# A hybrid decoder step on one core: first expert's rows gathered without the last tiles, loop heads aligned, weights issued without a wait

## The chip, the cores and the metric

The kernel runs on one core of a Trainium2 chip. The metric is the device time of one execution in microseconds. The engines of the core work in parallel: TensorE (PE, its weight loads PEld), VectorE (DVE), ScalarE (ACT), GpSimd (POOL) and SyncE (SP, which here only issues DMAs). They meet at semaphores.

## What is computed

A step of a decoder with one layer, for 1024 prompt tokens and 64 sample tokens of 1024 features, everything in float32. Its core:

```python
h = rmsnorm(x, norm1_g); proj = h @ w_in
uv = gelu(proj[..., :1024]); u = uv[..., :512]; v = layernorm(uv[..., 512:])
p = proj[..., 1024:]
ya = chunk_spatial_gate(u, v, a_ws, a_bs)      # u * (tril(W_s) @ v + b) in chunks of 128
yb = multiscale_pool(p, ...)                   # windows 2/4/8/16, then a map per group
x = x + concat([ya, yb]) @ w_out
h2 = rmsnorm(x, norm2_g)
eidx, gates = hier_route(h2, ...)              # one of 4 groups, then 2 of its 8 experts
x = x + moe_ffn(h2, eidx, gates, w1, w3, w2)   # out = (silu(h @ w1) * (h @ w3)) @ w2 of 32 experts
y = rmsnorm(x, normf_g)
```

The outputs are y for prompt and sample, the last 15 rows of p for each, and v of the sample.

## The kernel before

**Tile stage.** The 1088 tokens are nine tiles, eight of 128 and a half tile of 64 (the samples). `pipeline` (L350) runs steps 0 to 10; steps 2 to 6 are a hardware loop (L353). In step i each engine treats tile i (`cur`), finishes tile i-1 (`prev`), ranks tile i-2 (`pprev`) and normalizes tile i+1 (`nxt`). On TensorE a step is: ranks, projections v (L1249), p and u (L1258), gating products (L1274), transposes of the next input (L1199 with `xn`), the maps of the pooled features (L1308, into bank 6 of PSUM), transposes of the previous h2 (L1199, `xn2`), first half of the output columns (L1326), logits (L1334), second half (L1342). VectorE makes `hT` from the transposes (L842) after it has made the gated half of `yT` (L1010, L1014), then scales the maps into the other half (L1031). In step 7 sixteen rows of p are turned (L1280) and copied out of bank 4 by ScalarE (L726).

**Routing.** `place` computes for each token two slots in `slot_table` in HBM, and GpSimd writes token and pair number there by two indirect DMAs for a tile (`place_tile`, L561). ScalarE reads the table twice: the entries of the first expert (L752, once tiles 0 to 7 are written, signalled by `first_in`), then the whole table (`spread` L760, `tabs` L763, once the half tile is written too, `table_late`). GpSimd gathers the first expert's rows of h2 from HBM (L574, `rows_in[0]`), the other experts' from `spread`. Of the half tile, the first expert's rows come from no gather: its h2 (`xq`) is multiplied by a one-hot matrix (`pick`, L887 and L1406) and added to the transposed gathered rows (L1401) in PSUM.

**Experts.** `triples` (L343) runs the 32 experts in blocks of three (`block_triple`): first one block of three, then a hardware loop of six passes (L346, 96, 80 and 64 token slots), one of three passes (80, 80, 64) and a last pair. For a block TensorE does 256 up projections (L1372, four chunks of weights), the transposes of the next block's rows (8, L1199), and 16 down projections (L1393, two chunks). A chunk is 1 MB; there are 18 buffers for chunks, three blocks. SP loads a chunk when `used` says that its buffer has been read (L470 by way of `load_weights`). Before the loop it issues the last six missing chunks (6 to 9, 16, 17): for these it waits for `rows_in[0]`, so that they do not start before the first gather has landed (L483).

## Time and profile before

| | us |
|---|---|
| median of 3 runs | 975.38 (974.15 to 977.6) |
| the profiled execution | 981.15 |
| its span, first to last instruction | 979.4 |
| PE busy | 888.5 |
| DVE, ACT, POOL busy | 280.8, 100.9, 155.3 |
| first expert's up projections begin | 397.39 |
| last down projections end | 943.6 |

The sum of the prediction is made in the profiled execution. It is 5.8 us above the median; what lies around the span is 1.75 us. A row of the timeline gives start, duration, engine, line, operation, what it writes and reads, the number of merged instructions, and in brackets the idle time of the engine before it with what ended it; "issue" means that the profile shows nothing that was waited for.

### The profile page before, as it was taken

Reading aid. Unit: us, or ns where it says so; the run is one execution under the profiler, and the core shown is the slowest. Engines: PE = TensorE matmul, PEld = TensorE weight load, DVE = VectorE, ACT = ScalarE, POOL = GpSimd, SP = SyncE. Lnnn points to the kernel's source line nnn. Section 1 sums busy time; section 2 is a strip of 40 time slices with the busy share of each in tenths; the row PEclk is TensorE's granted clock in tenths of the full one; section 3 lists DMA queues with packets and bytes.
Section 4 is the critical chain, followed back from the end, with each engine's and each line's share of the span. In section 5 each row is a group of like instructions: output and inputs, shape, how many; then the busy total and the mean of one; then the engine's idle time right before and its main releaser. Section 6 shows DMA issues by size and latency. Waiting matters only on the chain. (4 is left out here: it accounts for less than half of the span.)

```text
span 979.4 us, 28026 instructions
## 1 busy us (share of the span) xinstructions
PE 888.5 (91%) x12186; PEld 641.1 (65%) x12186; DVE 280.8 (29%) x838; ACT 100.9 (10%) x158; POOL 155.3 (16%) x262
## 2 busy tenths in 40 slices
PE   4899999999999994999999899997999999999940
PEld 2766848667585762778677576776676767777630
DVE  2544555645556355330101001010010101010106
ACT  0110100101001011010010000000101010101014
POOL 1000100000000002122131302221221322222110
PEclk9999999999999996899999899999999999999985
DMA  9770210201011047999999999999999999999628
GB/s 336 260 271 1 88 39 4 86 0 43 21 64 44 3 140 274 398 400 377 370 399 396 395 370 378 409 389 406 359 396 403 392 407 392 406 395 405 249 68 321
DMA packets 57407, 258.42 MB, mean 264 GB/s; under 512 B 10633, under 2 KB 11713, under 8 KB 40436
## 3 DMA queue, kind: packets, MB, share of 16 engines
q1 hardware_dynamic: 47436, 237.98, 60.9%
q0 software_dynamic: 9264, 19.36, 8.0%
q8 instruction: 56, 0.92, 0.4%
q10 hardware_dynamic: 640, 0.07, 0.1%
q14 instruction: 11, 0.09, 0.0%
HBM read 240.33 MB, written 25.04 MB: 271 GB/s over the span
## 5 line engine op out<-in xcount | busy, mean ns | idle before, releaser
L1372 PEld LDWEIGHTS ps<-hT,big 128*64 128x64 f32 x8192 | 300.1, 139 | 47.1 <-issue 44.7
L1372 PE MATMUL ps<-hT,big 128*64 128x80 f32 (+2 forms) x8192 | 309.8, 236 | 18.2 <-issue 15.1
L1393 PE MATMUL ps<-big,poolT 128*80 128x512 f32 (+2 forms) x512 | 191.2, 594 | 0.6 <-issue 0.6
L1146 DVE TENSOR_TENSOR poolT<-u,ps 128x320 f32<-128x320 f32 (+2 forms) x32 | 15.6, 486 | 427.1 <-PE ps L1372 427.1
L1393 PEld LDWEIGHTS ps<-big,poolT 128*80 128x80 f32 (+2 forms) x512 | 64.5, 150 | 103.1 <-issue 102.0
L1258 PEld LDWEIGHTS ps<-hT,big 128*64 128x64 f32 x2048 | 111.6, 137 | 6.1 <-issue 6.1
L1258 PE MATMUL ps<-hT,big 128*64 128x128 f32 x2048 | 113.6, 273 | 0.0
L584 POOL DMA_INDIRECT x_rows<-xn,sidx x22 | 32.7, 1487 | 278.1 <-ACT xn L782 268.3
L561 POOL DMA_INDIRECT slot_table<-ids,dest x18 | 18.8, 1042 | 300.6 <-DVE dest L899 297.5
L1249 PE MATMUL ps<-big,hT 128*128 128x512 f32 x128 | 58.9, 611 | 4.2 <-DMA big<-in_w_in 2.8
L1326 PE MATMUL ps<-big 128*128 128x512 f32 x128 | 56.4, 593 | 2.1 <-DVE big L1031 2.1
L1342 PE MATMUL ps<-big 128*128 128x512 f32 x128 | 57.0, 598 | 0.0
L782 ACT ACTIVATE xn<-ps,gslot 80x1024 f32<-80x1024 f32 (+1 forms) x21 | 23.3, 1110 | 260.1 <-PE ps L1393 247.8
L1249 PEld LDWEIGHTS ps<-big,hT 128*128 128x128 f32 x128 | 24.3, 195 | 33.4 <-issue 26.7
L1326 PEld LDWEIGHTS ps<-big 128*128 128x128 f32 x128 | 23.7, 190 | 29.2 <-issue 29.0
L1342 PEld LDWEIGHTS ps<-big 128*128 128x128 f32 x128 | 23.7, 190 | 27.6 <-issue 27.3
L1199 PE MATMUL ps<-ident,xn 128*128 128x128 f32 (+1 forms) x144 | 20.5, 289 | 18.6 <-DVE xn L836 8.3
L1063 DVE TENSOR_TENSOR hT<-ps,g2t 128x768 f32<-128x768 f32 (+1 forms) x32 | 28.0, 875 | 27.6 <-PE ps L1199 18.8
L579 POOL DMA_INDIRECT gslot<-gate_rows,pidx x32 | 32.2, 1007 | 21.1 <-POOL sidx L630 13.3
L1199 PEld LDWEIGHTS ps<-ident,xn 128*128 128x128 f32 (+1 forms) x144 | 18.0, 194 | 20.0 <-issue 15.2
L584 POOL DMA_INDIRECT x_rows<-bands,sidx x10 | 14.6, 1460 | 92.6 <-DVE bands L1153 79.4
L703 ACT ACTIVATE xn<-big 128x1024 f32 (+2 forms) x9 | 9.5, 1057 | 171.9 <-DVE big L969 171.9
(202 smaller groups left out, 564.8 us busy)
## 6 DMA issues: line engine op xcount, KB each, us to landing
big<-in_exp_w SPq DMA_DIRECT2D x192, 1024.0 KB, 11.1
big<-in_w_in SPq DMA_DIRECT2D x4, 1536.0 KB, 12.7
big<-in_w_out SPq DMA_DIRECT2D x2, 2048.0 KB, 16.3
x_rows<-big SPq DMA_DIRECT2D x8, 512.0 KB
h_rows<-xn SPq DMA_DIRECT2D x8, 512.0 KB, 2.9
big<-x_rows SPq DMA_DIRECT2D x8, 512.0 KB, 6.9
out_y_prompt<-big SPq DMA_DIRECT2D x8, 512.0 KB, 2.8
big<-in_x_prompt SPq DMA_DIRECT2D x1, 3072.0 KB, 11.2
```

Source lines behind the costliest of these rows:

```text
L561: pool.indirect_dma_start(slot_table, bass.IndirectOffsetOnAxis(ap=dest[0:m, j, c:c + 1], axis=0), ids[0:m, j, c, :], None, bounds_check=N ...
L579: pool.indirect_dma_start(dst, None, gate_rows, bass.IndirectOffsetOnAxis(ap=idx.bitcast(U32), axis=0), bounds_check=last_pair, oob_is_err ...
L584: pool.indirect_dma_start(x3_rows, bass.IndirectOffsetOnAxis(ap=idx.bitcast(U32), axis=0), src, None, bounds_check=last_row, oob_is_err=Tr ...
L782: act.activation(ys[s][0:m, :], ps[0:m, 5:7, :].rearrange("p a n -> p (a n)"), ACT.Copy, scale=gslot[s][0:m, 0:1]).then_inc(y_ready, 1)
L1063: dve.tensor_tensor(xT[:, :, 0:ways * i].rearrange("p k (w i) -> p k w i", i=i), wide.rearrange("p k (i w) -> p k w i", w=WAYS)[:, :, 0:wa ...
L1199: last = pe.transpose(ps[:, bank + c // 4, (c % 4) * P:(c % 4) * P + m], xs[:, c, :], ident[0:m, 0:m])
L1249: last = pe.matmul(ps[:, 2, :], hT[:, k, :], win[:, k, AW:2 * AW], start=(k == 0), stop=(k == KD - 1))
L1258: last = pe.matmul(ps[c * NS:(c + 1) * NS, bank, j * P:(j + 1) * P], win[:, k, at:at + NS], hT[:, k, :], start=(k == 0), stop=(k == KD - 1 ...
L1326: last = pe.matmul(ps[0:m, 6, :], yT[:, k, 0:m], wout[:, k, 0:512], start=(k == 0), stop=(k == KD - 1))
L1342: last = pe.matmul(ps[0:m, 7, :], yT[:, k, 0:m], wout[:, k, 512:D], start=(k == 0), stop=(k == KD - 1))
L1372: last = pe.matmul(out[c * w:(c + 1) * w, j, 0:m], up_weights(n)[:, k, j * P + c * w:j * P + (c + 1) * w], xT[:, 4 * half + k, 0:m], start ...
L1393: last = pe.matmul(ps[first:first + m, 5 + cols, :], hhT[:, 2 * half + k, 0:m], down_weights(n)[:, k, cols * 512:(cols + 1) * 512], start= ...
```

## The change

- On TensorE each of the two expert loops gets its head aligned to 256 instruction slots (`addr_align`).
- The transposes of the next input move between the projections p and u, and `take_hT` on VectorE behind `pool_tile`. The maps of a full tile go to bank 4 instead of 6, and the first four output products no longer wait for `ybT_ready`; in step 7 the maps wait for `rows_copied`.
- The first table is read after tiles 0 to 6 (ScalarE, in step 8, ahead of u's GELU), and the first expert's gather covers those seven tiles only. Tile 7 gets a one-hot matrix (`pick7`) and a copy of its h2 (`xq7`, in `bands`); `first_rows` does the transposes of the gathered rows and tile 7's products in step 10, ahead of the ranks of the half tile. Its table writes come behind the gather on GpSimd and count as late ones.
- SP no longer waits for `rows_in[0]`: the six chunks are issued as soon as the output products are done and the outputs have landed.

Left out below are the constant, registers, the changed counts of the semaphore `table_late` (now 64), that tile 7's store of h2 counts for `h2_late`, the place where `first_rows` is called (ahead of the ranks in step 10), and VectorE's wait before it overwrites the half tile's `xn2`, which is the same as ScalarE's.

```diff
--- before.py
+++ after.py
...
@@ -192,7 +193,9 @@
         turn_int = routing[:, 3, 0:NE].bitcast(I32)
         turn_row = sb("turn_row", [P, NE])
         slot_row, slot_int, pick = routing[:, 0, :], routing[:, 1, :].bitcast(I32), routing[:, 2, :]
+        pick7 = routing[:, 1, :]
         xq = junk.rearrange("t (k p) -> t k p", k=KD)
+        xq7 = bands.rearrange("t (k p) -> t k p", k=KD)
         filler = xg[0][:, 0:NE * REG * 2 // P].bitcast(I32)
 
 
@@ -343,6 +346,8 @@
 
             block_triple(0, (CAP,) * SETS)
             for lo, hi, caps_of in CLASSES:
+                if eng is nc.tensor:
+                    eng.addr_align(FETCH_BLOCK)
                 with eng.Fori(lo, hi) as h:
                     block_triple(h, caps_of)
             block_triple(FINAL, FINAL_CAPS)
...
@@ -479,7 +484,6 @@
                     sp.wait_ge(used, before if isinstance(h, int) else sp.to_reg(before))
                     load_chunk(turn[s], n)
 
-            sp.wait_ge(rows_in[0], 16)
             sp.wait_ge(out_b, NT)
             for n in range(CH, 10):
                 load_chunk(FIRST + 1, n)
...
@@ -587,10 +592,14 @@
 
             pool.wait_ge(filled, FILLED)
             pool.wait_ge(first_in, 16 * WAYS)
-            pool.wait_ge(h2_stored, 16 * LAST)
-            gather(xg[0][:, :], first_tab[:, 0:1], rows_in[0])
+            pool.wait_ge(h2_stored, 16 * (LAST - 1))
+            pool.indirect_dma_start(
+                xg[0][:, :], None, h2_rows[0:(LAST - 1) * P, :],
+                bass.IndirectOffsetOnAxis(ap=first_tab[:, 0:1].bitcast(U32), axis=0),
+                bounds_check=last_early, oob_is_err=False).then_inc(rows_in[0], 16)
+            place_tile(LAST - 1, P, table_late)
             place_tile(LAST, NS, table_late)
-            pool.wait_ge(h2_late, 16)
+            pool.wait_ge(h2_late, 16 * 2)
 
             def expert_of(h, s):
 
...
@@ -699,7 +708,11 @@
                     act.wait_ge(x2_ready, i)
                     reached(act, rs2, i - 1)
                     reached(act, x2T_done, i - 1)
-                    reached(act, h2_stored, 16 * (i - 1))
+                    if prev == "sample":
+                        act.wait_ge(h2_late, 16)
+                        act.wait_ge(xq_made, 1)
+                    else:
+                        reached(act, h2_stored, 16 * (i - 1))
                     act.activation(xn2[0:m, :], xres[0:m, i - 1, :], ACT.Square,
                                    accum_out=ss2[0:m, 0:1]).then_inc(sq2, 1)
                 if nxt:
@@ -725,6 +738,11 @@
                         act.wait_ge(rows_turned, 1)
                         act.activation(xg[1][0:HALO, 0:AW], ps[0:HALO, 4, :], ACT.Copy).then_inc(rows_copied, 1)
                     if cur == "sample":
+                        act.wait_ge(table_stored, 16 * 2 * (LAST - 1))
+                        for w in range(WAYS):
+                            act.dma_start(first_tab[w:P:WAYS, :],
+                                          slot_table.rearrange("(r e) c -> r e c", e=NE)[w * P // WAYS:(w + 1) * P // WAYS, FIRST, :])\
+                                .then_inc(first_in, 16)
                         act.wait_ge(proj_u, i + 1)
                         act.wait_ge(yaT_ready, i)
                         take(u, 3, cur, ACT.Gelu).then_inc(u_gelu, 1)
@@ -739,6 +757,8 @@
                         act.activation(yT[:, 0:HEADS, 0:m],
                                        ps[:, 5, :].rearrange("p (k n) -> p k n", n=P)[:, :, 0:m],
                                        ACT.Copy).then_inc(yaT_ready, 1)
+                        act.wait_ge(x2n_ready, LAST)
+                        act.activation(xq7, xn2.rearrange("t (p k) -> t k p", k=KD), ACT.Copy).then_inc(xq_made, 1)
 
             act.wait_ge(in_x0, 16)
             square1(0, P, xres[:, 0, :])
@@ -747,15 +767,10 @@
 
             act.wait_ge(x2n_ready, NT)
             act.activation(xq[0:NS, :, :], xn2[0:NS, :].rearrange("t (p k) -> t k p", k=KD), ACT.Copy).then_inc(xq_made, 1)
-            act.wait_ge(table_stored, 16 * 2 * LAST)
-            for w in range(WAYS):
-                act.dma_start(first_tab[w:P:WAYS, :],
-                              slot_table.rearrange("(r e) c -> r e c", e=NE)[w * P // WAYS:(w + 1) * P // WAYS, FIRST, :])\
-                    .then_inc(first_in, 16)
             act.wait_ge(dest_ready, NT)
             act.activation(rd[:, :, :], rd[:, :, :], ACT.Exp).then_inc(gate_exp, 1)
             act.activation(vd[:, :], vd[:, :], ACT.Exp).then_inc(gate_exp, 1)
-            act.wait_ge(table_late, 16 * 2)
+            act.wait_ge(table_late, 16 * 4)
             for w in range(WAYS):
                 act.dma_start(spread[w:P:WAYS, :, :].rearrange("p e c -> p (e c)"),
                               slot_table.rearrange("(r e) c -> r (e c)", e=NE)[w * P // WAYS:(w + 1) * P // WAYS, :])\
@@ -882,9 +897,9 @@
                 dve.scalar_tensor_tensor(rs[0:m, :], ps[0:m, 5, 0:NE], float(NE), base[0:m, :], ALU.mult, ALU.add)\
                     .then_inc(r2_step, 1)
                 dve.wait_ge(r2_step, 4 * i + 1)
-                if m == NS:
+                if m == NS or isinstance(i, int) and i == LAST - 1:
                     dve.wait_ge(slot_row_made, 1)
-                    dve.tensor_scalar(pick[0:m, :], slot_row[0:m, :], rs[0:m, FIRST:FIRST + 1], mk[0:m, FIRST:FIRST + 1],
+                    dve.tensor_scalar((pick if m == NS else pick7)[0:m, :], slot_row[0:m, :], rs[0:m, FIRST:FIRST + 1], mk[0:m, FIRST:FIRST + 1],
                                       ALU.is_equal, ALU.mult).then_inc(pick_made, 1)
                 dve.scalar_tensor_tensor(base[:, :], ps[:, 5, NE:2 * NE], float(NE), base[:, :], ALU.mult, ALU.add)\
                     .then_inc(rank_taken, 1)
...
@@ -1006,6 +1025,8 @@
                     dve.wait_ge(share_step, 7)
                 if cur and cur != "sample":
                     pool_tile(i, cur == "first")
+                    if nxt:
+                        take_hT(i + 1, m_of(nxt))
                     dve.wait_ge(z_done, i + 1)
                     dve.tensor_tensor(ya[:, :], ps[:, 5, :], bias.rearrange("p h n -> p (h n)"), ALU.add).then_inc(z_biased, 1)
                     dve.wait_ge(z_biased, i + 1)
@@ -1022,14 +1043,12 @@
                         last = dve.scalar_tensor_tensor(ya[0:m, c], ps[0:m, 5, c], bst_s[0:m, h:h + 1],
                                                         u[0:m, c], ALU.add, ALU.mult)
                     last.then_inc(ya_ready, 1)
-                if nxt:
-                    take_hT(i + 1, m_of(nxt))
                 if cur:
                     m = m_of(cur)
                     dve.wait_ge(yb_done, i + 1)
                     reached(dve, out_b, i)
                     dve.tensor_tensor(yT[:, HEADS:KD, 0:m],
-                                      ps[:, 6, :].rearrange("p (g n) -> p g n", n=P)[:, :, 0:m],
+                                      ps[:, 6 if cur == "sample" else 4, :].rearrange("p (g n) -> p g n", n=P)[:, :, 0:m],
                                       bsc[:, :].unsqueeze(2).to_broadcast([P, GROUPS, m]), ALU.mult)\
                         .then_inc(ybT_ready, 1)
                 if prev:
...
@@ -1250,6 +1271,10 @@
                                              start=(k == 0), stop=(k == KD - 1))
                         last.then_inc(proj_v, 1)
                         for bank, part, free, done in ((4, 2, p_copied, proj_p), (3, 0, u_gelu, proj_u)):
+                            if bank == 3 and nxt:
+                                pe.wait_ge(xn_ready, i + 2)
+                                reached(pe, h2T_ready, i - 1)
+                                turn(xn, m_of(nxt), xT_done)
                             reached(pe, free, i)
                             for j in range(AW // P):
                                 for k in range(KD):
@@ -1291,10 +1316,6 @@
                                                      src[0:kk, g * P + c * w:g * P + (c + 1) * w], bnd[0:kk, g, 0:m],
                                                      start=(n == 0), stop=(n == 1), skip_group_check=True)
                         last.then_inc(pooled, 1)
-                if nxt:
-                    pe.wait_ge(xn_ready, i + 2)
-                    reached(pe, h2T_ready, i - 1)
-                    turn(xn, m_of(nxt), xT_done)
                 if cur:
                     m = m_of(cur)
                     if cur == "sample":
@@ -1302,10 +1323,13 @@
                         turn(ya, m, yaT_done, HEADS, 5, whole=True)
                     pe.wait_ge(poolT_ready, i + 1)
                     reached(pe, x2a_ready, i)
+                    maps = 6 if cur == "sample" else 4
+                    if isinstance(i, int) and i == LAST - 1:
+                        pe.wait_ge(rows_copied, 1)
                     w = P // SPLIT if cur == "sample" else P
                     for g in range(GROUPS):
                         for c in range(P // w):
-                            last = pe.matmul(ps[c * w:(c + 1) * w, 6, g * P:g * P + m], bw[:, g, c * w:(c + 1) * w],
+                            last = pe.matmul(ps[c * w:(c + 1) * w, maps, g * P:g * P + m], bw[:, g, c * w:(c + 1) * w],
                                              poolT[:, g, 0:m], start=True, stop=True, skip_group_check=True)
                     last.then_inc(yb_done, 1)
                 if prev:
@@ -1318,11 +1342,13 @@
                     if isinstance(i, int) and i == 0:
                         pe.wait_ge(in_wout, 32)
                     pe.wait_ge(yaT_ready, i + 1)
-                    pe.wait_ge(ybT_ready, i + 1)
                     if cur == "sample":
+                        pe.wait_ge(ybT_ready, i + 1)
                         half_tile_output(range(2))
                     else:
                         for k in range(KD):
+                            if k == HEADS:
+                                pe.wait_ge(ybT_ready, i + 1)
                             last = pe.matmul(ps[0:m, 6, :], yT[:, k, 0:m], wout[:, k, 0:512],
                                              start=(k == 0), stop=(k == KD - 1))
                         last.then_inc(out_a, 1)
@@ -1342,6 +1368,19 @@
                         last = pe.matmul(ps[0:m, 7, :], yT[:, k, 0:m], wout[:, k, 512:D],
                                          start=(k == 0), stop=(k == KD - 1))
                     last.then_inc(out_b, 1)
+
+            def first_rows():
+
+                pe.wait_ge(rows_in[0], 16)
+                xs = xg[0].rearrange("t (p k) -> t k p", k=KD)
+                for c in range(KD):
+                    pe.matmul(ps[:, c // 4, (c % 4) * P:(c % 4 + 1) * P], xs[:, c, :], ident[:, :], is_transpose=True,
+                              start=(c % 4 == 0), stop=False, skip_group_check=True)
+                pe.wait_ge(xq_made, 1)
+                pe.wait_ge(pick_made, 1)
+                for c in range(KD):
+                    pe.matmul(ps[:, c // 4, (c % 4) * P:(c % 4 + 1) * P], xq7[:, c, :], pick7[:, :],
+                              start=False, stop=False, skip_group_check=True)
 
             pe.wait_ge(in_first, 32)
             pe.wait_ge(xn_ready, 1)
@@ -1395,13 +1434,8 @@
                                                  start=(half + k == 0), stop=(half + k == 2), skip_group_check=True)
                         last.then_inc(used, 1)
 
-            pe.wait_ge(rows_in[0], 16)
-            xs = xg[0].rearrange("t (p k) -> t k p", k=KD)
-            for c in range(KD):
-                pe.matmul(ps[:, c // 4, (c % 4) * P:(c % 4 + 1) * P], xs[:, c, :], ident[:, :], is_transpose=True,
-                          start=(c % 4 == 0), stop=False, skip_group_check=True)
-            pe.wait_ge(xq_made, 1)
-            pe.wait_ge(pick_made, 1)
+            pe.wait_ge(xq_made, 2)
+            pe.wait_ge(pick_made, 2)
             for c in range(KD):
                 last = pe.matmul(ps[:, c // 4, (c % 4) * P:(c % 4 + 1) * P], xq[0:NS, c, :], pick[0:NS, :],
                                  start=False, stop=True, skip_group_check=True)
```

TensorE, the loop of the tile stage from the gating products on, before:

```order
L1274 MATMUL ps<-done_early,v 128x128 [waits rank_taken,v_ready]
L1274 MATMUL ps<-done_early,v 128x128 x3
L1295 REGISTER_ALU
L1199 MATMUL ps<-ident,xn 128x128 [waits h2T_ready,xn_ready]
L1199 MATMUL ps<-ident,xn 128x128 x7
L1308 MATMUL ps<-poolT,done_early 128x128 [waits x2a_ready,poolT_ready]
L1308 MATMUL ps<-poolT,done_early 128x128 x3
L1199 MATMUL ps<-ident,xn 128x128 [waits hT_ready,x2n_ready]
L1199 MATMUL ps<-ident,xn 128x128 x7
L1326 MATMUL ps<-big 128x512 [waits ybT_ready,yaT_ready]
L1326 MATMUL ps<-big 128x512 x7
```

and now, from the transposes between p and u on:

```order
L1218 MATMUL ps<-ident,xn 128x128 x7
L1283 MATMUL ps<-hT,big 64x128 [waits u_gelu]
L1283 MATMUL ps<-hT,big 64x128 x63
L1299 MATMUL ps<-done_early,v 128x128 [waits rank_taken,v_ready]
L1299 MATMUL ps<-done_early,v 128x128 x3
L1332 MATMUL ps<-poolT,done_early 128x128 [waits x2a_ready,poolT_ready]
L1332 MATMUL ps<-poolT,done_early 128x128 x3
L1218 MATMUL ps<-ident,xn 128x128 [waits hT_ready,x2n_ready]
L1218 MATMUL ps<-ident,xn 128x128 x7
L1352 MATMUL ps<-big 128x512 [waits yaT_ready]
L1352 MATMUL ps<-big 128x512 x3
L1352 MATMUL ps<-big 128x512 [waits ybT_ready]
```

The transposes of `xn` stand between p and u, and the output products are in two parts with a wait each.

TensorE between the tile stage and the first expert (`xg` gathered rows, `routing` the one-hot, `junk` the half tile's h2, `bands` tile 7's), before:

```order
L1334 MATMUL ps<-rw,done_early 64x36 [waits h2T_ready]
L1334 MATMUL ps<-rw,done_early 64x36 x7
L1234 MATMUL ps<-mk,tri 64x32 [waits mk_ready]
L1235 MATMUL ps<-mk,ones 128x32
L1401 MATMUL ps<-ident,xg 128x128 [waits rows_in0]
L1401 MATMUL ps<-ident,xg 128x128 x7
L1406 MATMUL ps<-routing,junk 128x128 [waits pick_made,xq_made]
L1406 MATMUL ps<-routing,junk 128x128 x7
L1372 MATMUL ps<-hT,big 64x96 [waits chunk_in0,xgT_ready]
L1372 MATMUL ps<-hT,big 64x96 x31
```

and now:

```order
L1360 MATMUL ps<-rw,done_early 64x36 [waits h2T_ready]
L1360 MATMUL ps<-rw,done_early 64x36 x7
L1377 MATMUL ps<-ident,xg 128x128 [waits rows_in0]
L1377 MATMUL ps<-ident,xg 128x128 x7
L1382 MATMUL ps<-routing,bands 128x128 [waits pick_made,xq_made]
L1382 MATMUL ps<-routing,bands 128x128 x7
L1255 MATMUL ps<-mk,tri 64x32 [waits mk_ready]
L1256 MATMUL ps<-mk,ones 128x32
L1440 MATMUL ps<-routing,junk 128x128 [waits pick_made,xq_made]
L1440 MATMUL ps<-routing,junk 128x128 x7
L1411 MATMUL ps<-hT,big 64x96 [waits chunk_in0,xgT_ready]
```

Gathered rows and tile 7's products have moved ahead of the ranks; only the half tile's products stay behind them.

ScalarE in step 8, the half tile (`oidx` is the first table), before:

```order
L689 ACTIVATE big<-ps 64x256 [waits v_ready,proj_v]
L690 ACTIVATE big<-ps 64x256
L689 ACTIVATE u<-ps 64x256 [waits yaT_ready,proj_u]
L690 ACTIVATE u<-ps 64x256
L689 ACTIVATE big<-ps 64x256 [waits halo_ready,proj_p]
L690 ACTIVATE big<-ps 64x256
L735 ACTIVATE poolT<-ps 128x4x64 [waits pooled]
L739 ACTIVATE big<-ps 128x4x64 [waits yaT_done]
L703 ACTIVATE xn,ss<-big 64x1024 [waits x2T_done,h2_stored,rs2,x2_ready]
```

and now:

```order
L743 DMA oidx<-slot_table 32x2 [waits table_stored]
L743 DMA oidx<-slot_table 32x2 x3
L698 ACTIVATE u<-ps 64x256 [waits yaT_ready,proj_u]
L699 ACTIVATE u<-ps 64x256
L698 ACTIVATE big<-ps 64x256 [waits halo_ready,proj_p]
L699 ACTIVATE big<-ps 64x256
L753 ACTIVATE poolT<-ps 128x4x64 [waits pooled]
L757 ACTIVATE big<-ps 128x4x64 [waits yaT_done]
L761 ACTIVATE bands<-xn 128x1024 [waits x2n_ready]
L716 ACTIVATE xn,ss<-big 64x1024 [waits h2_late,x2T_done,xq_made,rs2,x2_ready]
```

The reads of the first table came behind all of this and now stand in the middle, behind a wait for tile 6's table writes; the copy of tile 7's h2 is new.

## Rows read from the trace of the kernel before

**Rows 1.** The page, busy time by engine.
```profile
PE 888.5 (91%) x12186; PEld 641.1 (65%) x12186; DVE 280.8 (29%) x838; ACT 100.9 (10%) x158; POOL 155.3 (16%) x262
```

**Rows 2.** Timeline of TensorE in the expert loops, in order of time.
```profile
505.98 10.73 PE L1372 MATMUL ps<-hT,big 128*64 128x96 f32 x256
...
559.08 4.10 PE L1372 MATMUL ps<-hT,big 128*64 128x96 f32 x47 [3.97 <-issue]
564.58 10.30 PE L1372 MATMUL ps<-hT,big 128*64 128x96 f32 x209 [1.41 <-issue]
...
609.61 0.34 PE L1372 MATMUL ps<-hT,big 128*64 128x64 f32 x4 [1.18 <-issue]
...
614.45 10.73 PE L1372 MATMUL ps<-hT,big 128*64 128x96 f32 x256
...
666.26 3.76 PE L1372 MATMUL ps<-hT,big 128*64 128x96 f32 x47 [2.72 <-issue]
...
720.73 10.73 PE L1372 MATMUL ps<-hT,big 128*64 128x96 f32 x256
...
769.72 9.48 PE L1372 MATMUL ps<-hT,big 128*64 128x80 f32 x256
...
818.37 9.22 PE L1372 MATMUL ps<-hT,big 128*64 128x80 f32 x256
...
865.87 9.20 PE L1372 MATMUL ps<-hT,big 128*64 128x80 f32 x256
```

**Rows 3.** Busy us by engine, granted clock (PEclk), DMA share, GB/s.
```profile
560.00:565.00 5.00, 3.59 (x45) 3.31 (x44) 0.00 (x0) 0.00 (x0) 1.78 (x4) 0.50 1.03 361
```

**Rows 4.** DMA queues: packets, MB, share; from 554.40 to 614.45, then 865.87 to 913.29.
```profile
q8 instruction: 9, 0.15, 1.1%
...
q1 hardware_dynamic: 3060, 17.28, 88.5%
```

**Rows 5.** SP's line L470, 540 to 570 us: nanoseconds min/median/max.
```profile
L470 SPq MOVE big<-in_exp_w x9: 29/29/88, 541.9 to 569.7; - x9
```

**Rows 6.** Timeline of step 4 of the tile loop.
```profile
205.41 1.22 DVE L842 TENSOR_TENSOR hT<-ps,g1t 128x1024 f32<-128x1024 f32 x1
...
206.77 1.14 PE L1199 MATMUL ps<-ident,xn 128*128 128x128 f32 x8 [0.96 <-DVE hT L842]
```

**Rows 7.** Timeline of step 7, ScalarE.
```profile
329.27 0.59 ACT L726 ACTIVATE xg<-ps 16x512 f32<-16x512 f32 x1 [1.52 <-PE ps L1280]
```

**Rows 8.** Timeline between the tile stage and the second expert, all engines.
```profile
376.31 1.16 POOL L561 DMA_INDIRECT slot_table<-ids,dest  x1 [0.30 <-issue]
...
382.45 2.49 ACTq L752 DMA_DIRECT2D oidx<-slot_table  x4
...
385.12 0.42 PE L1234 MATMUL ps<-mk,tri 64*64 64x32 f32 x2 [4.61 <-DVE mk L873]
...
387.08 1.05 POOL L574 DMA_INDIRECT xg<-h_rows,oidx  x1 [9.62 <-issue]
...
389.67 0.92 POOL L561 DMA_INDIRECT slot_table<-ids,dest  x1 [0.30 <-issue]
...
390.65 1.97 PE L1401 MATMUL ps<-ident,xg 128*128 128x128 f32 x8 [4.55 <-DMA xg<-h_rows,oidx]
...
391.72 2.65 ACTq L760 DMA_DIRECT2D spread<-slot_table  x4
...
392.56 3.78 PE L1406 MATMUL ps<-routing,junk 64*128 64x128 f32 x16
...
397.39 4.30 PE L1372 MATMUL ps<-hT,big 128*64 128x96 f32 x64 [1.05 <-DVE hT L1063]
...
402.37 1.04 POOL L574 DMA_INDIRECT xg<-h_rows,gidx  x1 [0.79 <-POOL gidx L609]
...
410.44 1.16 PE L1199 MATMUL ps<-ident,xg 128*128 128x128 f32 x8 [0.42 <-DMA xg<-h_rows,gidx]
```

16 lines of the change are left out of this document (12 added, 4 removed).

## The prediction

> **What bounds the kernel now.** I read the page first: the tensor engine is counted busy for 888.5 of 979.4 us, and every weight load has one matmul [rows 1]. So what counts is where that engine stands still, and the views to read are its own timeline and, at each hole, who ended it. The expert stage (397 us to 944 us) comes first, since it is the longest. Its two loops begin a pass at the rows with 256 (or, after a stall, 47) up projections [rows 2]. From one pass to the next the first loop takes 53.10 us (505.98 to 559.08), 55.37, 51.81, 54.47, and then 48.99 us (720.73 to 769.72); the second loop takes 48.65 and 47.50 us. The work of a pass of the first loop is always the same, so 48.99 us is what it costs and the rest is loss. The reader is to see three things in the rows: holes of 3.97 and 2.72 us ahead of a pass; a hole of 1.41 us behind its first 47 matmuls and one of 1.18 us ahead of its last four; and that after the first hole 47 matmuls took 4.10 us (87 ns each) where 256 take 10.73 us (42 ns each), with a granted clock of 0.50 from 560 to 565 us [rows 3], the lower of TensorE's two levels (1.2 of 2.4 GHz). Nobody is named as releaser ("issue"), so no other engine is waited for. The DMA view gives the releaser: in the pass with the holes the instruction queue moved nine packets, 0.15 MB, that is 16 KB each [rows 4]. The two passes next to it have no row of that queue at all, nor have the second and third pass of the second loop. The third pass and the fifth fetch their code anew; the others don't.
>
> **Alignment of the loops.** A pass has 3 x (256 + 8 + 16) matmuls and as many weight loads, 1680 instructions. The stall behind 47 pairs lies 94 instructions from the head, the one ahead of the last four matmuls at about 1630 [rows 2]: 94 + 6 x 256. So a 16 KB packet is 256 instructions, the head now lies 162 instructions into its block, and the body touches eight blocks (94, six whole ones, some 55). The second loop has as many instructions and begins where the first ends, 55 to 65 into a block: 60 + 1680 touches seven, and it isn't fetched again. With the head at the start of a block the first loop needs 6.6 blocks, so seven, like the second one now. I take it that it then behaves like the second: the four passes 505.98 to 720.73 cost 4 x 48.99 = 195.96 us and not 214.75. **Gain 18.8 us.** The second loop has its seven blocks either way. Price: up to 255 empty instructions ahead of each head; for the second loop 7 x 256 - 1683 = 109. No row shows an empty instruction; a register move takes 29 ns [rows 5], so 3.2 us, up to 7.4 us for 255, and the engine still has the last down projection queued (between 610 and 614.45 us in pass three, rows 2). Between 0 and 5 us for both heads, and I take 0.5, since most of it lies under queued matmuls. **Net 18.3 us.**
>
> The Trainium skill (Advanced Engine Details and Errata, section ISA Cache) says that the cache is 128 KB on TensorE in lines of 16 KB or 256 instructions, which is eight lines. The trace agrees with the 256, and by eight lines even the present body would only just fit, with none left for the line behind it. The same section says "Only 2 cache lines!". By that a body of seven lines would be fetched in every pass, aligning would bring nothing, and the sum would be 18 us smaller; the passes of the second loop without an instruction packet speak against it.
>
> **Tile stage.** Now the transposes of the next input stand behind the gating products, the vector engine turns them into hT only from 205.41 us, and the next transposes wait for that: 0.96 us [rows 6]. With the transposes between the two projections, hT is made while the gating products and the maps run, and the output products need only half of yT at first, so the 1.1 us in which the maps are scaled is hidden behind those products and the transposes. The hole stands once in each of six tiles (1 to 6), so 6 x 0.96 = 5.8 us go. What is late next in such a tile is yaT: add and multiply after hT end some 1.4 us behind it, and maps and transposes (2.2 us) cover that. In tile 7 the maps now go to bank 4 and wait until ScalarE has copied 16 rows out of it; the copy (0.59 us, [rows 7]) lay under transposes until now: 0.8 us lost with its two semaphores. In the last half tile ScalarE issues four reads of the first table, 2.5 us long, ahead of u's GELU, and waits for tile 6's table writes. Writes took 2.1 us to land on a quiet DMA (389.67 to 391.72) and at most 6.1 us beside weights (376.31 to 382.45) [rows 8]. They now start some 7 us ahead of the last copy of that tile, so between 0 and 2 us; I take 0, since the weights there come later. **Gain 5.0 us.**
>
> **Hand-over to the experts.** Before: ranks of the last half tile at 385.12, gathered rows land at 390.65, one-hot products 392.56 to 396.34, first expert 397.39 [rows 8]. Now the gather and tile 7's products come earlier, behind the logits: transposes 1.9 us and products 3.78 us, together 5.7 us in a hole of 4.6 us, so the ranks start 1.1 us later; the second one-hot on the vector engine adds 0.35 us. From ranks to one-hot 1.6 us, products 3.8, hT 1.05: 385.12 + 1.45 + 1.6 + 3.8 + 1.05 = 393.0. **The first expert starts 4.4 us earlier, but this isn't yet a gain**, for the next wait is nearly tight: the second expert's rows are waited for at 410.44 us, with the engine idle for 0.42 us. Behind that stands a chain: table writes (389.67), landing, read of the whole table (391.72), gather (402.37), landing [rows 8]. The table writes come 1.4 us later (391.1). Before, they flew alone, since SP held the weights until the first gather had landed; now six chunks (6 MB) are issued some 13 us earlier and are in flight. Landing 2.1 to 6.1 us later: 393.2 to 397.2. From the table read's issue to the gather's issue 10.65 us beside weights; the small first table took 4.6 us up to its gather on a quiet DMA (382.45 to 387.08), with the index copy 5.7. The gather itself 8.1 us beside weights (402.37 to 410.44) or 3.6 alone (387.08 to 390.65). Ends: 402.5 and 416.0. The engine itself comes to this point at about 405.5. The early chunks are done at about 395 and the next ones are issued only at about 401, so the read falls into a quiet stretch and the gather into a busy one: 396 + 5.7 + 8.1 = 409.8. I take **0**, with 4.4 us won and 5.6 us lost as ends. A hole of 4 us there can also bring the lower clock, as the hole of 3.97 us did: 256 up projections took 14.4 us instead of 10.7 (rows 2), up to 4 us more.
>
> **Sum.** 18.3 + 5.0 + 0 = 23.3 us. The profiled execution took 981.15 us (span 979.4), so 957.8; the median of the runs shown is 975.38, and by it the time is **952.1 us**.
>
> **Rivals.** *Weights become the bound.* In the last full pass the weight queue moved 17.28 MB in 47.42 us [rows 4]: 2.88 us for a chunk, 17.3 us for an expert, at a DMA that is full. The engine would want one each 16.3 us in the first loop and 15.8 us in the second. It lives on three experts of buffers, some 50 us less 8 us of latency; 18 x 1.0 + 9 x 1.5 = 31 us are used up, so about 10 us are left and nothing waits. At 3.0 us for a chunk it would be 18 x 1.7 + 9 x 2.2 = 50 us, a wait of 8 us: 960 us. For it: the queue is full already. Against: with its six chunks issued earlier it starts ahead. Chance 0.2. *The second table read is late*: the long end above with a clock loss, 952.1 + 5.6 + 4 = 961.7 us. Chance 0.12. *Aligning does nothing* (the refetch has another cause than the eighth block): 952.1 + 18.3 = 970.4 us. Against it speaks only that the second loop is clean. Chance 0.08. *Slower:* seven blocks with the head on a boundary don't stay either, and every back edge fetches. The odd passes cost (53.10 + 55.37) - 2 x 48.99 = 10.5 us each time; five back edges of the first loop and two of the second give 73.5 us where 18.8 are paid now: 975.38 + 54.7 - 5.0, about 1025 us. It decides from the point where fewer than eight blocks stay. The clean second loop speaks against it. Chance 0.04. *Quick hand-over*, 4.4 us better than the sum, 948 us: 0.1. My forecast itself, within 3 us: 0.46.
>
> **How the numbers follow.** The range takes in both ends of the hand-over, the pads and the waiting weights: 942 to 966 us; left out are the idle alignment and the slower case, and what I can't see. About 0.3% (2.9 us) is what a measurement of this kernel tells from no change. Only the slower case ends above it, 0.04; within it falls a piece of the idle alignment together with a late table, 0.03; faster 0.93.
>
> **What would show it.** Right: passes of about 49.0 us throughout the first loop, no instruction packets in its passes two to six, no hole of 2 us ahead of a pass, tiles of 40.4 us without the 0.96 us; a first expert at about 393 less 5 us and a hole of some 4 us ahead of the second expert's transposes. Wrong: instruction packets in passes three and five, holes that a weight chunk ends after 800 us, or a hole of over 8 us at the second expert.

## The result: 963.5 us

The changed kernel takes **963.5 us** (median; 962.97 to 964.93), the kernel before 974.76 us (973.2 to 977.6) beside it. The ratio is 0.9884, interval 0.9858 to 0.9909: 11.3 us less, where 23.3 us less were forecast. The time lies in the range and the direction is right; half of the gain is missing. The profiled execution took 963.73 us, its span is 961.9.

The page of the changed kernel, beside [rows 1] (busy time by engine) and [rows 4] (the instruction queue: packets, MB, share; over the span it moved 56 packets before):

```profile
PE 879.2 (91%) x12202; PEld 634.1 (66%) x12202; DVE 280.4 (29%) x839; ACT 102.8 (11%) x159; POOL 155.2 (16%) x262
...
q8 instruction: 39, 0.64, 0.3%
```

TensorE's timeline at a pass of the first loop that was the refetching one in [rows 2], then at the entry of the second loop and in its first pass (start, duration, idle time before it):

```profile
508.94 10.73 PE L1411 MATMUL ps<-hT,big 128*64 128x96 f32 x256
...
556.72 3.47 PE L1411 MATMUL ps<-hT,big 128*64 128x96 f32 x80
...
744.30 3.65 PE L1432 MATMUL ps<-big,poolT 128*64 128x512 f32 x16
752.08 10.78 PE L1411 MATMUL ps<-hT,big 128*64 128x80 f32 x254 [4.12 <-issue]
764.41 0.35 PE L1411 MATMUL ps<-hT,big 128*64 128x80 f32 x2 [1.55 <-issue]
...
781.32 1.19 PE L1411 MATMUL ps<-hT,big 128*64 128x80 f32 x28 [0.56 <-issue]
...
797.84 1.79 PE L1411 MATMUL ps<-hT,big 128*64 128x64 f32 x53 [1.28 <-issue]
```

The pass takes 47.78 us (508.94 to 556.72), has no stall behind its 47th pair, and the instruction queue is silent from the second to the sixth pass. But the second loop starts behind 4.12 us in which TensorE stands still and no engine is named. The granted clock from 750 to 755 us is 0.71, between the lower level (0.50) and full speed.

All engines between the half tile and the second expert, beside [rows 8]:

```profile
380.00 1.97 PE L1377 MATMUL ps<-ident,xg 128*128 128x128 f32 x8
...
381.77 2.75 PE L1382 MATMUL ps<-routing,bands 128*128 128x128 f32 x16
...
384.67 0.30 PE L1255 MATMUL ps<-mk,tri 64*64 64x32 f32 x2 [0.16 <-DVE mk L888]
...
388.84 0.91 POOL L566 DMA_INDIRECT slot_table<-ids,dest  x1 [0.30 <-issue]
...
389.12 2.86 PE L1411 MATMUL ps<-hT,big 128*64 128x96 f32 x64 [1.05 <-DVE hT L1082]
...
394.50 3.06 ACTq L775 DMA_DIRECT2D spread<-slot_table  x4
...
405.06 1.07 POOL L579 DMA_INDIRECT xg<-h_rows,gidx  x1 [0.79 <-POOL gidx L618]
...
409.89 1.97 PE L1218 MATMUL ps<-ident,xg 128*128 128x128 f32 x8 [9.69 <-DMA xg<-h_rows,gidx]
...
411.65 8.28 PE L1432 MATMUL ps<-big,poolT 128*96 128x512 f32 x16
```

The first expert starts at 389.12 and not at 397.39 us, 8.3 us earlier. Then TensorE waits 9.69 us for the second expert's rows, which come at 409.89 where they came at 410.44. All of what was won is lost (the fourth expert starts at 457.20, before at 455.74), and the granted clock falls to 0.50 from 405 to 410 us: the down projection takes 8.28 us and not the 7.03 us that it takes at the full clock.

### The profile page after: what moved, and what is told of

Read it like the earlier page. It is cut to its first block and busy times, and to the rows that moved or that the text cites. A ratio compares the mean times of both kernels' runs of the same rounds, so it can differ in the third digit from the quotient of the medians.

```text
span 961.9 us, 28224 instructions
## 1 busy us (share of the span) xinstructions
PE 879.2 (91%) x12202; PEld 634.1 (66%) x12202; DVE 280.4 (29%) x839; ACT 102.8 (11%) x159; POOL 155.2 (16%) x262
## 5 line engine op out<-in xcount | busy, mean ns | idle before, releaser
L1411 PEld LDWEIGHTS ps<-hT,big 128*64 128x64 f32 x8192 | 290.0, 138 | 36.5 <-issue 35.2
L1411 PE MATMUL ps<-hT,big 128*64 128x80 f32 (+2 forms) x8192 | 295.1, 234 | 12.6 <-issue 11.5
L1283 PEld LDWEIGHTS ps<-hT,big 128*64 128x64 f32 x2048 | 111.5, 137 | 7.0 <-issue 6.1
L797 ACT ACTIVATE xn<-ps,gslot 80x1024 f32<-80x1024 f32 (+1 forms) x21 | 23.3, 1110 | 270.6 <-PE ps L1432 270.6
L1218 PE MATMUL ps<-ident,xg 128*128 128x128 f32 x168 | 25.2, 295 | 9.7 <-DMA xg<-h_rows,gidx 9.7
## 6 DMA issues: line engine op xcount, KB each, us to landing
big<-in_x_prompt SPq DMA_DIRECT2D x1, 3072.0 KB, 11.3
```

What stands on the lines that cost most here:

```text
L797: act.activation(ys[s][0:m, :], ps[0:m, 5:7, :].rearrange("p a n -> p (a n)"), ACT.Copy, scale=gslot[s][0:m, 0:1]).then_inc(y_ready, 1)
L1218: last = pe.transpose(ps[:, bank + c // 4, (c % 4) * P:(c % 4) * P + m], xs[:, c, :], ident[0:m, 0:m])
L1283: last = pe.matmul(ps[c * NS:(c + 1) * NS, bank, j * P:(j + 1) * P], win[:, k, at:at + NS], hT[:, k, :], start=(k == 0), stop=(k == KD - 1 ...
L1411: last = pe.matmul(out[c * w:(c + 1) * w, j, 0:m], up_weights(n)[:, k, j * P + c * w:j * P + (c + 1) * w], xT[:, 4 * half + k, 0:m], start ...
```

## The experiments

One table holds what the timelines of all kernels give, so that each experiment can be read by stage (us, worked out from starts and ends of matmuls). *Tiles*: from the ranks of tile 0 to those of the half tile. *Hand-over*: from there to the start of the fourth expert, where the first loop begins. *Loops*: from there to the end of the last down projection. What lies ahead is 97 to 102 us, what lies behind 35.2 to 36.7. *Slack* is how long the fourth weight chunk of the last expert but one had landed before it was used.

| kernel | tiles | hand-over | loops | slack | median |
|---|---|---|---|---|---|
| before (profiled) | 286.55 | 70.62 | 487.86 | – | – |
| b_again | 286.53 | 70.60 | 478.27 | 13.4 | 973.28 |
| b_align | 286.53 | 72.40 | 468.33 | 5.0 | 965.96 |
| b_align_one | 286.52 | 70.96 | 472.79 | 6.3 | 967.25 |
| b_align_tiles | 283.82 | 72.39 | 467.97 | 3.7 | 959.85 |
| b_align_tiles_free | 283.82 | 78.77 | 468.71 | 4.5 | 969.47 |
| b_align_tiles_branch | 283.81 | 71.39 | 466.85 | 0.04 | 957.96 |
| changed kernel | 286.57 | 72.53 | 468.87 | 4.9 | 963.50 |
| a_no_align | 286.73 | 72.99 | 521.72 | 20.0 | 1021.35 |
| a_read_later | 284.09 | 73.73 | 468.01 | 4.7 | 961.91 |
| a_hold | 286.48 | 68.92 | 471.67 | 0.04 | 962.90 |
| a_hold_rows | 289.83 | 60.98 | 482.76 | 0.04 | 966.02 |
| a_hold_table | 286.60 | 69.37 | 468.22 | 2.6 | 961.97 |
| a_branch | 286.46 | 72.47 | 466.49 | 0.04 | 961.64 |
| a_branch_later | 285.40 | 72.98 | 466.53 | 0.04 | 960.11 |
| a_hold_table_best | 284.28 | 69.38 | 467.45 | 0.04 | 957.07 |
| a_offset | 286.96 | 78.11 | 467.56 | 0.04 | 971.05 |
| a_branch_light | 287.20 | 72.59 | 537.46 | 0.04 | 1041.58 |

The stages are those of one profiled execution each. How far such a stage moves by itself is seen in b_align and b_align_one, whose code is the same up to the second loop: their first ranks come at 102.16 and 100.31 us, their hand-over differs by 1.4 us. A single difference of that size in these columns isn't a finding; the steps of the tile loop and the clean passes agree within 0.1 us in kernels of the same order, but for the profiled execution of before.

### Alignment alone, one loop alone, all but alignment

The line goes into the kernel before, for both loops (b_align) or for the first (b_align_one); or it is taken out of the changed kernel (a_no_align). b_again is the kernel before once more.

```
             for lo, hi, caps_of in CLASSES:
+                if eng is nc.tensor:              # b_align_one: and lo == 1
+                    eng.addr_align(FETCH_BLOCK)
```

> The kernel before with nothing but both expert loop heads aligned. Theory A (the alignment gives its 18 us, the profiled execution of before was some 6 us worse than the usual one, so against the median only 12 to 13 us of it show): 962 to 964 us by the median, ratio 0.987; passes of the first loop 47.8 us, an entry stall of some 4 us at the second loop. Theory B (the alignment gives less than the profile shows and the hand-over eats nothing): 968 us or more. If the tile stage and the hand-over together are worth about nothing, this kernel is as fast as the changed one (963.5).

> Only the first loop's head is aligned. By the eight-block reading the second loop's head then lies about 150 instructions into its block and its body touches eight blocks: its third pass is fetched anew, with a hole of 2.5 to 4 us ahead of it and packets of the instruction queue in it, 5 to 11 us slower than b_align. Rival (a loop suffers for another reason than the count of blocks, such as its length): second loop clean as in the kernel before, and this kernel 2 to 4 us faster than b_align, since it has no padding and no entry stall there.

> The changed kernel without the alignment. The new instructions ahead of the first loop move its head from 162 to about 210 in its block, still eight blocks: passes three and five refetched. Theory A: 974 to 976 us, that is all of the gain goes and the other parts are worth about nothing (minus 2 to plus 1 us). Theory B (the other parts bring the 5 us of the tile stage): 969 to 970 us.

> The kernel before once more, for a second trace of it. Theory A: its first loop loses clearly less than the 20 us of the first trace (313.98 us for six passes, against six times 47.8 = 287), because the holes at the refetched passes and the lower clock behind them vary: six passes in about 307 us, time about 975. Rival: the passes are the same within 1 us and the 6 us lie in another place (the weights' or inputs' landing).

Measured: b_align 965.96 us, ratio 0.9912 (0.9894 to 0.993). b_align_one 967.25, 0.9924 (0.9908 to 0.9941). a_no_align **1021.35**, 1.0501 (1.0469 to 1.0534). In b_align_one the second loop has no hole at its entry, but its third pass now refetches: 54.33 us, holes of 3.83 us ahead of it and 2.78 us behind its 47th pair. That is the pattern of [rows 2], moved to the other loop: by the same count its head lies 162 instructions into a block and its body touches eight. In a_no_align the first loop's head moved, since the code ahead of it grew, and its timeline reads:

```profile
512.48 2.83 PE L1409 MATMUL ps<-hT,big 128*64 128x96 f32 x32 [4.41 <-issue]
517.72 10.74 PE L1409 MATMUL ps<-hT,big 128*64 128x96 f32 x224 [2.42 <-issue]
...
562.30 0.80 PE L1409 MATMUL ps<-hT,big 128*64 128x64 f32 x19 [1.47 <-issue]
```

The second hole stands behind 32 pairs, 64 instructions: the head is 192 into its block, again eight blocks. Now every pass from the second to the sixth refetches (nine packets in each of passes two to five, seven in the sixth; 56.2 to 60.6 us a pass), not every second one. So eight blocks is what costs, and how much depends on where in the block the head lies; why, the runs don't tell. Neither theory had this: without the line the rest of the change would have made the kernel 47 us slower.

b_again has its holes in the same places as [rows 2] and the same 56 packets, but its clean pass takes 47.77 us and its loops 478.27. In the profiled execution of before a clean pass took 48.99 us and the loops 487.86; its refetched passes are 2.2 us longer (the second) and 0.4 us shorter (the third) than those of b_again. That execution took 981.15 us as a whole, where the median is 975.38.

### What the padding costs

a_branch lets TensorE jump over the empty instructions. a_offset puts the first head at slot 96, so that the first loop needs some 160 empty instructions and the second some 13 instead of 109.

```
-                    eng.addr_align(FETCH_BLOCK)
+                    eng.addr_align(FETCH_BLOCK, max_nops=0)                 # a_branch
+                    eng.addr_align(FETCH_BLOCK, offset=96 if lo == 1 else 0) # a_offset
```

> The changed kernel with the same alignment, but the padding ahead of a head is branched over instead of executed. Theory P (the hole of 4.12 us ahead of the second loop is the time of some 109 empty instructions, 70 ns each, less what is queued): the hole goes, with it a stretch at the lower clock, 958 to 960 us. Rival Q (the hole is the fetch of the block that the head now begins): the hole stays between 3 and 5 us and the time within 0.3% of 963.5 us.

> The changed kernel, but the first loop's head is put 96 slots behind a block boundary rather than on one. Its body of 1683 or so instructions still ends in the seventh block (96 + 1683 is under 7 x 256), and the second loop, aligned to a boundary as before, then needs about 13 empty instructions ahead of it and not 109. Ahead of the first loop there are some 160 of them and not 64. Theory 'seven blocks is what counts, and the hole of 4.12 us at the second loop is the padding that TensorE runs through': all nine passes stay free of refetches (47.77 and 46.06), the hole at the second loop vanishes, and one of the same kind stands ahead of the first loop if 160 exceed what its queue hides. Sum 961.5 to 964. Rival 'the head itself must lie on a boundary': the first loop's passes take 50 to 55 us again, and the time is 975 or more. Rival 'the hole is the fetch of the loop's own blocks': 4 us stay at the second loop.

Measured: a_branch 961.64 us, 0.9869 (0.9852 to 0.9885); a_offset 971.05, 0.9969 (0.9951 to 0.9988). In a_branch the 4.12 us are gone and the two passes beside them fall from 52.06 and 52.06 to 47.77 and 49.15: **the padding cost 7.2 us** in these two passes, the hole and 2.9 us more in the pass behind it. In a_offset all passes stay free of refetches, so a head need not lie on a boundary if seven blocks suffice. The hole moves to the first loop, as the empty instructions do:

```profile
462.71 12.32 PE L1411 MATMUL ps<-hT,big 128*64 128x96 f32 x256 [5.69 <-issue]
```

With 94 of them there (b_align) the hole was 0.79 us: 4.9 us for 66 more, 74 ns each. At 74 ns the 160 take 11.8 us, the 109 ahead of the second loop 8.1; less the holes of 5.69 and 4.12 us that leaves 6.2 and 4.0 us hidden, about as much as the down projections queued there can cover (7.03 and 3.65 us). The sum expected for a_offset was wrong by that hole and by holes at the end, next.

But of these 7.2 us, and of 2.0 us more in the first pass, a_branch kept 2.4 in the loops, and its median is 1.9 us better: 6.9 us went back in the ninth pass and the last pair. TensorE at the last three experts of a_branch:

```profile
883.55 1.94 PE L1432 MATMUL ps<-big,poolT 128*64 128x512 f32 x8 [1.05 <-DMA big<-in_exp_w]
886.57 1.94 PE L1432 MATMUL ps<-big,poolT 128*64 128x512 f32 x8 [1.08 <-DMA big<-in_exp_w]
889.14 7.38 PE L1411 MATMUL ps<-hT,big 128*64 128x80 f32 x192 [0.64 <-DMA big<-in_exp_w]
897.59 2.43 PE L1411 MATMUL ps<-hT,big 128*64 128x80 f32 x64 [1.06 <-DMA big<-in_exp_w]
...
920.63 1.94 PE L1432 MATMUL ps<-big,poolT 128*64 128x512 f32 x8 [0.84 <-DMA big<-in_exp_w]
```

Each is ended by a weight chunk. In the changed kernel a chunk of the sixth expert lands 43 us before its use, one of the 18th 22 us, of the 30th 11 us, and the slack of the table is 4.9 us. In b_again the 18th expert still has 40 us: there the refetches gave the stream time to catch up. In a_branch it is 0.04 us.

### Is it the weights?

a_branch_later joins a_branch and a_read_later (below). a_branch_light fetches of each expert's sixth chunk only half the partitions, in 27 of 32 experts, so part of its outputs comes from other weights.

```
+                if half:                          # a_branch_light, c == CH - 1
+                    dst, src = dst[0:P // 2], src[0:P // 2]
```

> The changed kernel with two edits at once: the padding ahead of the loops branched over (alone: 961.64 us), and step 8's first table read issued behind the copy of p (alone: 961.91 us). Each alone makes something 2 to 4 us shorter on TensorE. Theory 'the weight stream binds': the expert at the end waits for its chunks whatever is won ahead, since the stream starts at the same place and moves the same bytes. With the padding branched over, the last chunk landed at 920.58 us and TensorE ended at 922.56; the theory expects the end within 1 us of 922.6, more holes ahead of the last three experts than that run's 5.6 us, and 961 us. Rival 'the two gains add': the first expert starts at 387.3, the hole at the second loop is gone, and the sum is 961.9 + 961.6 - 963.5 = 960.0 us, with no more late holes than in that run, or fewer.

> The changed kernel with the padding branched over, and of the weights that the loops load, the sixth chunk of each expert fetched by half (64 of 128 partitions), for 27 of 32 experts: 14 MB less of some 182 MB; the products still run over all of them, so part of the outputs is computed from other weights. Theory 'the weight stream binds from about 750 us on': with a twelfth less to move, every chunk lands ahead of its use, the late holes (5.6 us from 883 us on, and a final stretch of 33.4 us where 29.8 is usual) vanish, the passes stay 47.77 and 46.06, and the time falls from 961.64 by 6 to 8 us, to some 954 to 956. Rival 'the late holes have another cause, such as the rows or the store of the results': the holes stay and the time moves by less than 1 us.

Measured: a_branch_later 960.11 us, 0.985 (0.9834 to 0.9866). That is the sum of both gains, but not in the way in which it was meant: the loops take 466.53 us again, with the same late holes, and what it won lies in the tiles. a_branch_light is a failed experiment: 1041.58 us, 1.071 (1.0672 to 1.0748). It moved 14 MB less, and slower (DMA view of a_branch_light, then of a_branch: bytes and mean rate, then the weight issues with their size and the median us from issue to landing):

```profile
DMA packets 53934, 243.94 MB, mean 237 GB/s; under 512 B 10643, under 2 KB 11723, under 8 KB 36980
...
big<-in_exp_w SPq DMA_DIRECT2D x165, 1024.0 KB, 28.2
big<-in_exp_w SPq DMA_DIRECT2D x27, 512.0 KB, 34.1
```

```profile
DMA packets 57390, 258.10 MB, mean 269 GB/s; under 512 B 10643, under 2 KB 11723, under 8 KB 40436
...
big<-in_exp_w SPq DMA_DIRECT2D x192, 1024.0 KB, 22.1
```

Between 700 and 900 us its DMA engines are as full as those of a_branch, but move 302 GB/s and not 398. So the run took no load off the stream, it added to it: the slack is used up by the 18th expert (1.7 us) and the loops grow by 71 us. The half chunk isn't slow by itself: the whole chunk issued just ahead of it takes 33.6 us at the median of the loops to land. The whole queue is slower, and why, this run doesn't tell. That weights can bind is shown; that fewer bytes would free the kernel isn't.

In the five kernels in which TensorE runs through no or hardly any padding ahead of the second loop (a_branch, a_branch_later, b_align_tiles_branch, a_hold_table_best, a_offset) the loops take 466.5 to 467.6 us, whenever the fourth expert starts (451.3 to 462.7 us), and 5 to 6 us of it are holes that end with a weight chunk or at its place. The reading is that the stream can't get further ahead than three experts of buffers, so that it sets how long the loops take and not when they end; an earlier start of the loops is kept.

### The hand-over

Each holds the six chunks of the third expert until something has landed; a_read_later moves the first table read behind ScalarE's copy of p.

```
+            sp.wait_ge(spread_in, 16 * WAYS)      # a_hold
+            sp.wait_ge(rows_in[1], 16)            # a_hold_rows
+            sp.wait_ge(table_late, 16 * 4)        # a_hold_table
             sp.wait_ge(out_b, NT)
             for n in range(CH, 10):
```

> The changed kernel, but SP issues the six further chunks only once the second table read has landed (spread_in). Theory C (the weights in flight slow the table writes, 5.6 us against 2.0 us, and the read): writes land some 3.6 us and the read some 5 us earlier, the hole ahead of the second expert falls from 9.69 to between 2 and 5 us, time 956 to 960 us. Rival W (the weights are then late, or the chain is no faster): the hole moves to the second expert's first up projections or stays above 8 us, 963 us or more.

> The changed kernel with the six chunks held until the second expert's gathered rows have landed. Theory C: the gather too flies alone, 3.6 us instead of 4.8, the hole ahead of the second expert's transposes is 0 to 2 us; the first chunk lands 3 us after the issue, in the shade of 7 us of down projections: 954 to 958 us, 1 to 3 us better than the hold for the table read. Rival W: the first up projections of the second expert wait for weights by 2 to 8 us, and the time is no better than with the shorter hold.

> The changed kernel with ScalarE's read of the first table moved behind its copy of p. If the 2.5 us of issuing ahead of u's GELU cost the hole of 1.07 us ahead of the pooling products and the dip of the clock behind it, this one is 1 to 2.5 us faster (961 to 962.5 us); the first gather comes 2 us later, which nobody waits for. Rival: the transposes then wait for poolT, whose copy stands behind the issues, and the time stays at 963.5.

Measured: a_hold 962.9 us, 0.9871 (0.9856 to 0.9886); a_hold_rows 966.02, 0.9899 (0.988 to 0.9917); a_read_later 961.91, 0.9868 (0.9853 to 0.9883). The longer the hold, the shorter the hand-over: the hole at the second expert is 9.69, 6.16, then none, the stage 72.5, 68.9, 61.0 us (in the profiled execution of a_hold_rows step 8 took 3.3 us longer than in the changed kernel, ahead of the hold and not by it). But the weights then start with less in hand: at the sixth expert 43, 36 and 21 us of slack, and the loops grow to 471.7 and 482.8 us. What is won ahead is given back at the end, and both times are those of the rival W, though the chain of the tables is faster, as theory C had it. In a_read_later the tiles are 2.5 us shorter. They lose the 1.07 us that the last of these rows of the changed kernel shows, and the half-clock time behind it, but 1.2 us come back in the hand-over and the median gains 1.6:

```profile
352.95 2.50 ACTq L743 DMA_DIRECT2D oidx<-slot_table  x4
355.55 0.38 ACT L698 ACTIVATE u<-ps 64x256 f32<-64x256 f32 x1 [6.57 <-issue]
...
357.17 0.33 PE L1315 MATMUL ps<-band_s,big 64*64 64x64 f32 x4 [1.07 <-ACT big L699]
```

### The tile stage, and the hand-over's two halves

b_align_tiles is b_align with the new order of the tile step (transposes between the projections, maps in bank 4, the split wait), and the old hand-over. In b_align_tiles_free only the hold of the weights is taken out.

```
-            sp.wait_ge(rows_in[0], 16)            # b_align_tiles_free
             sp.wait_ge(out_b, NT)
```

> The kernel before with both loops aligned (alone: 965.96 us, ratio 0.9912) and with the tile stage's new order, bank and split wait, but with the old hand-over: the eighth tile's rows come by table and gather, the table read stays ahead of the weights. Theory 'the tile stage won 4.3 us in six tiles and lost it again, partly by the changes of the hand-over': here tile 7 and step 8 have no early table read and no table writes to wait for, so most of the 4.3 us reaches the first expert: b0 at 397 to 398 and not 401.2, and 962 to 963 us. Rival 'the order itself loses the gain again in the last tiles': b0 moves by less than 1 us and the time stays 965 to 966.

> Both loops aligned, the tile stage's new order, the old hand-over (all eight tiles' first rows by table and gather; alone: 959.85 us), but the weights no longer held until those rows are gathered: the one part of the changed hand-over by itself. Theory 'early weights cost the hand-over': the first table read and the gather of the first rows, issued at 378.8 and 383.3 and landed by 387, now lie beside weights and take 5 to 10 us longer, so the first expert starts at 398 to 402 rather than 393.8, the time is 964 to 969. Rival 'the weights don't matter here': the first expert stays at 394, and the earlier stream gives the last experts 1 us: 959.

> The changed kernel with the six chunks of the third expert's weights held until the four late table writes have landed, rather than issued at once (963.5 us) or behind the spread read (962.9 us, whose weights then came too late at the end by 3.6 us). Theory 'the early weights cost the hand-over, a short hold gives it back': the table writes land 2 us and not 5.6 us behind their issue, at about 391, the second expert's rows wait some 6 us for and not 9.7, the fourth expert starts at 454 to 455 and not 457.2; the weights' slack five experts in is 38 to 40 us, so at most 1 us is given back in the last experts: 960.5 to 961.5. Rival 'the eighth tile's order costs it, not the weights': the fourth expert starts at 456 or later and the time stays at 963.

Measured: b_align_tiles **959.85 us**, 0.9852 (0.9837 to 0.9868): better than the changed kernel with a smaller change. b_align_tiles_free 969.47, 0.9943 (0.9927 to 0.996). a_hold_table 961.97, 0.9867 (0.985 to 0.9883); its fourth expert starts at 454.11 us as expected, its median is 0.5 us above. b_align_tiles is 2 us better than either theory had it, since its tile 0 is earlier too. Between the first two only one wait differs, and it is 9.6 us. Their first table read, gather and first rows, b_align_tiles and then b_align_tiles_free:

```profile
383.32 1.05 POOL L577 DMA_INDIRECT xg<-h_rows,oidx  x1 [9.62 <-issue]
...
387.09 1.97 PE L1409 MATMUL ps<-ident,xg 128*128 128x128 f32 x8 [4.74 <-DMA xg<-h_rows,oidx]
...
387.10 3.26 SPq L473 DMA_DIRECT2D big<-in_exp_w  x6
```

```profile
378.31 2.49 ACTq L754 DMA_DIRECT2D oidx<-slot_table  x4
...
386.96 1.05 POOL L576 DMA_INDIRECT xg<-h_rows,oidx  x1 [12.96 <-issue]
...
394.42 1.97 PE L1408 MATMUL ps<-ident,xg 128*128 128x128 f32 x8 [11.80 <-DMA xg<-h_rows,oidx]
```

The gather takes 3.8 us alone and 7.5 beside weights, the table read up to the gather's issue 4.5 (378.78 to 383.32) and 8.7. So early weights cost the old hand-over 9.6 us by the medians (8.9 by the ratios; the profiled executions are 7.4 us apart, 6.4 of them in the hand-over). The new one, which issues its first gather at 357.74 us, 19 us ahead of those six chunks, escapes most of it and loses 1.5 us by the medians (963.5 to 961.97) and 3.2 in the profiled stage, at its table writes and the second expert's rows. What the order of the tile step brings is seen in *tiles*, 2.7 us less, and at tile 0, where the hole at the gating maps and that of the transposes go (before, then b_align_tiles):

```profile
43.82 7.11 PE L1326 MATMUL ps<-big 128*128 128x512 f32 x16 [2.09 <-DVE big L1031]
...
82.61 1.13 PE L1199 MATMUL ps<-ident,xn 128*128 128x128 f32 x8 [0.96 <-DVE hT L842]
```

```profile
43.50 1.96 PE L1334 MATMUL ps<-big 128*128 128x512 f32 x4 [1.45 <-DVE big L1019]
```

### All of it together

> As the run with aligned loops, new tile order and old hand-over (959.85 us), the padding branched over. Its stretch from the fourth expert's start to the last down projection took 467.97 us with the padding; the two runs of the changed kernel with the padding branched over took 466.49 and 466.53, with 5 to 6 us of holes for weights at the end. Theory 'the weight stream sets the length of the loops, since it can run only three experts ahead': 466.5 here too, so 1.5 us of the 4.1 are gained, 958.4. Rival 'the gains add': 4 us less, 956.

> The changed kernel with the six chunks held until the late table writes have landed, the first table read behind the copy of p, and the padding branched over. Theory 'early weights cost the hand-over and the stream sets the length of the loops': the fourth expert starts at 453 to 454, from there 466.5 to 467.5 us: the end at 920 to 921, 957.5 to 958.5 us. Rival 'the hold is given back in full at the end': the stretch grows by what the fourth expert's start gains, 960.1 us as without the hold.

Measured: b_align_tiles_branch 957.96 us, 0.9823 (0.9807 to 0.9839), its loops 466.85 us, as the theory of the weight stream had it; **a_hold_table_best 957.07 us**, 0.9816 (0.9799 to 0.9832), 6.4 us under the changed kernel and not clearly faster than b_align_tiles_branch. Its table writes are issued at 386.08 and landed by 388.13, the weights follow in the same moment, and the hole at the second expert is 3.80 us:

```profile
386.08 0.91 POOL L567 DMA_INDIRECT slot_table<-ids,dest  x1 [0.30 <-issue]
...
388.13 2.81 ACTq L776 DMA_DIRECT2D spread<-slot_table  x4
388.16 22.86 SPq L475 DMA_DIRECT2D big<-in_exp_w  x11
...
397.50 1.07 POOL L580 DMA_INDIRECT xg<-h_rows,gidx  x1 [0.79 <-POOL gidx L619]
...
404.31 1.16 PE L1219 MATMUL ps<-ident,xg 128*128 128x128 f32 x8 [3.80 <-DMA xg<-h_rows,gidx]
```

## Why the prediction was half wrong

The missing 12 us are accounted for by the runs: alignment brought 8.5 us (974.43 to 965.96) and not 18.3; the new order of the tile step 5.9 more (ratio 0.9912 to 0.9852) and not 5.0; the rest of the change took 3.1 back (0.9852 to 0.9884) where 0 stood. The intervals of the last two ratios overlap, but no run of the changed kernel (962.97 us and more) was as fast as the slowest of b_align_tiles (961.36), and in the traces the fourth expert starts 3.4 us later.

- **Mechanism of the alignment: right.** Eight blocks against seven, the packets gone, the passes clean. The gain in the four passes too: 20.7 us against b_again (211.77 to 191.09). Less 2.4 in the first pass, 7.9 in the two passes at the second loop's entry and 0.9 behind the loops, 9.4 us are left in the table's loops. By the Trainium skill's "Only 2 cache lines!" (Advanced Engine Details and Errata, section ISA Cache) a body of seven would be fetched in every pass; passes of 47.77 us without packets say otherwise. The 128 KB in lines of 16 KB of the same section, eight lines, agree with the traces in that seven blocks stay, but bodies of eight didn't.
- **The step that failed: the price of the padding.** The sum had 0.5 us, from a 29 ns register move of another queue [rows 5] and from the belief that queued matmuls cover it. It is 7.2 us. The queued down projection ended at 747.95 us and covered too little; the hole also brought the lower clock. The upper end of the range for it, 5 us, was too low as well. The first pass took 51.74 us in the changed kernel, 49.30 in b_again, and 49.70 to 51.20 in other aligned kernels. It is the pass in which the body is fetched first (seven packets in the changed kernel), and holes that no engine ends stand in it: two here (1.51 and 1.77 us, below), one of 1.27 us in b_again. The prediction had no term for it; why these holes differ stays open.

```profile
469.49 0.38 PE L1411 MATMUL ps<-hT,big 128*64 128x96 f32 x2 [1.51 <-issue]
...
502.66 1.79 PE L1411 MATMUL ps<-hT,big 128*64 128x64 f32 x53 [1.77 <-issue]
```

- **Clearing the refetch took away what fed the weights.** The prediction left 10 us of slack and said that nothing waits. It was 4.9 us: right for this kernel, by little. Its drain was sized well: 31 us were forecast for the two loops, and 31.4 are used up between the sixth expert's second chunk and the 30th's. Without the padding nothing is left, and the rival "weights become the bound" is true of every version that branches over it.
- **Tile stage: the new order near the sum, but the table reads priced at 0 cost 2.5 us.** In *tiles* five steps are 0.7 us shorter each (a sixth lies ahead of it) where six times 0.96 stood, and step 7 is 0.8 us longer, as forecast: 2.7 us (286.53 to 283.82 in b_align_tiles). What made up for the rest is the start, which the sum didn't have: the first ranks come at 97.0 to 98.3 us in all kernels with the new order, at 98.6 to 102.2 in the four without; in three of these four the half clock is granted near 44 us, behind the 2.09 us hole. In the changed kernel the reads of the first table in step 8, and the wait for tile 6's writes ahead of them (issued at 348.16, reads from 352.95), delay u's GELU: step 8 takes 26.76 us up to the next ranks, 24.22 before and 24.23 in a_read_later. So *tiles* is 286.57 us, as before. In the traces this is most of the 3.4 us above; by the median a_read_later gains 1.6.
- **Hand-over: taken at 0 between a gain of 4.4 and a loss of 5.6.** From the half tile's ranks to the fourth expert it takes 72.53 us, 72.39 in b_align_tiles: the 0 holds there, but as the sum of parts that are off. The first expert came nearly as the sum had it (393 less 5, measured 389.12). The second expert's rows were put at 409.8 and, with the tiles' gain, 5 us ahead of that, 404.8; they came at 409.89, behind a hole of 9.69 us, over the 8 us that were to show this step wrong. Of the 5.1 us between, the late table writes were issued at 388.84 and not 386.1, mostly since the table reads had eaten the tiles' gain; they took 5.7 us to land where 4.9 were used. **The largest error is the next term:** from the second table read to the gather's issue the sum had 5.7 us, since that was to fall into a quiet stretch between the early chunks (done "at about 395") and the next ones ("only at about 401"). It measures 10.56 us (394.50 to 405.06). There was no such stretch: the last of the six chunks landed at 397.61, and SP issued the next at 395.39. The gather took 4.8 us where 8.1 stood, which gave 3.3 back. With the weights held until the table is read (a_hold) the same read takes 6.1 us, and the gather behind it, now beside the weights, 9.4:

```profile
390.93 2.42 ACTq L776 DMA_DIRECT2D spread<-slot_table  x4
...
397.01 1.07 POOL L580 DMA_INDIRECT xg<-h_rows,gidx  x1 [0.79 <-POOL gidx L619]
...
406.39 1.97 PE L1219 MATMUL ps<-ident,xg 128*128 128x128 f32 x8 [6.16 <-DMA xg<-h_rows,gidx]
```

  That the weights had been held for a reason was seen; what their early issue costs alone, 9.6 us, is measured in the old order.
- **The profiled execution.** The sum subtracted from 981.15 and then from the median. It lay 5.8 us above the median and its clean passes were 1.2 to 1.4 us longer than those of b_again; the differences between its passes were sound (18.8 us against 20.7), its lengths weren't.

## What to carry to other kernels

Align a hot loop when its body then touches one fetch block less, and branch over the padding rather than run through it. Code added ahead of a loop moves its head: 30 slots turned a refetch in every second pass into one in all. Before a stall is removed from a kernel that streams weights, measure how long before its use each chunk lands, near the end; and hold bulk transfers back while small ones on the critical chain land, but not longer than the stream can spare: in the old hand-over a hold was worth 9.6 us, in the new one 1.5 (962.0 for 963.5), and the longest of three holds lost 2.5 (966.0).

## What the hardware showed that wasn't expected

- A loop of eight 256-instruction blocks was refetched in every second pass with its head at slot 162, in every pass with its head at slot 192 (7 to 9 packets, 56 to 61 us for 47.8). Seven blocks stayed, with the head at slot 0 and at slot 96.
- Empty instructions cost about 74 ns each on TensorE beyond what queued matmuls cover, by the holes of two runs (94 and 160 of them), against 29 ns for a register move on SP's queue.
- With one chunk in six fetched to 64 partitions only, the whole weight stream was slower: 302 GB/s for 398 between 700 and 900 us, at DMA engines as full.
- Small table writes landed 2.0 us behind their issue with the weights held, 5.7 us beside six chunks (388.84 to 394.50); from a table read to the gather that needs it 6.1 us without and 10.6 us beside weights.
